# Block 1's share of the expert layer moved ahead: dots split in two, V rows weighed in strips beside the gate batches

**Profile.** The page is one execution under the profiler, slowest core; times in us unless marked ns, Lnnn a source line. Parts: engine busy times, 40 slices in busy tenths (PEclk is TensorE's granted clock), DMA queues, the critical chain, the costliest instruction groups (busy, mean ns, idle before and its releaser), DMA issues.

```text
span 2991.8 us, 25139 instructions
## 1 busy us (share of the span) xinstructions
PE 2453.1 (82%) x7931; PEld 1308.4 (44%) x7931; DVE 2306.4 (77%) x4807; ACT 481.4 (16%) x951; POOL 1556.8 (52%) x1312
## 2 busy tenths in 40 slices
PE   6999976779788896558999999999888898989400
PEld 3445633336333364555555555555444454444200
DVE  6034787897468278997999988888676887877998
ACT  1021133331232212552000000000000100000000
POOL 0000244370374475334666776667575666666774
PEclk9999988899899997889999999999999999999755
DMA  6124667692697899789999999999999999999996
GB/s 223 56 92 149 216 197 258 225 326 95 214 365 271 340 370 373 265 278 346 401 397 395 400 401 401 402 397 394 398 395 405 385 405 401 404 402 406 364 378 238
DMA packets 306675, 959.46 MB, mean 321 GB/s; under 512 B 28656, under 2 KB 83696, under 8 KB 305008
## 3 DMA queue, kind: packets, MB, share of 16 engines
q0 software_dynamic: 185472, 675.37, 59.1%
q1 hardware_dynamic: 114912, 246.44, 22.7%
q10 hardware_dynamic: 6160, 36.05, 3.3%
HBM read 920.00 MB, written 37.75 MB: 320 GB/s over the span
## 4 chain that ended last, share of the span: by engine, by line
PE 31%; DVE 27%; DMA 19%; POOL 13%; issue 6%; ACT 3%; DVEq 0%; SPq 0%; ACTq 0%
POOL arena L893 13%; DMA arena<-in_peer_u,arena 10%; PE bank L1309 7%; DVE arena L671 7%; DMA arena<-in_peer_v,arena 7%; DVE arena L590 6%; PE bank L1396 6%; PE bank L1404 6%; PE bank L1180 5%; DVE arena L739 2%; DVE arena L743 2%; DMA arena<-in_w_out 1%; PE bank L1262 1%; DVE arena L736 1%; PE bank L1316 1%
## 5 line engine op out<-in xcount | busy, mean ns | idle before, releaser
L893 POOL DMA_INDIRECT arena<-in_peer_u,arena x640 | 808.0, 1263 | 829.7 <-DVE arena L590 448.2
L893 POOL DMA_INDIRECT arena<-in_peer_v,arena x640 | 737.9, 1153 | 394.0 <-DVE arena L671 168.3
L590 DVE SCALAR_TENSOR_TENSOR arena<-arena 128x1024 f32<-128x1024 f32 x640 | 765.9, 1221 | 141.6 <-DMA arena<-in_peer_u,arena 137.5
L1396 PE MATMUL bank<-arena 128*128 128x384 f32 x2048 | 712.3, 503 | 72.8 <-DMA arena<-in_u_tiles 59.9
L671 DVE SCALAR_TENSOR_TENSOR arena<-arena 128x1024 f32<-128x1024 f32 x512 | 657.2, 1284 | 116.1 <-DMA arena<-in_peer_v,arena 76.9
L1404 PE MATMUL bank<-arena 128*128 128x512 f32 x1536 | 686.8, 597 | 13.5 <-DVE arena L754 13.5
L1396 PEld LDWEIGHTS bank<-arena 128*128 128x128 f32 x2048 | 402.3, 197 | 391.1 <-issue 94.2
L1404 PEld LDWEIGHTS bank<-arena 128*128 128x128 f32 x1536 | 293.4, 191 | 360.4 <-issue 328.6
L1130 ACT ACTIVATE arena<-bank 128x384 f32<-128x384 f32 x128 | 62.5, 491 | 1224.9 <-PE bank L1396 1178.9
L1309 PE MATMUL bank<-arena 128*128 128x384 f32 (+1 forms) x768 | 231.1, 455 | 2.5 <-issue 2.4
L1387 PE MATMUL bank<-arena 128*128 128x128 f32 x768 | 117.5, 316 | 75.2 <-ACT arena L1117 58.0
(11 more groups left out here) (139 smaller groups left out, 1855.6 us busy)
## 6 DMA issues: line engine op xcount, KB each, us to landing
arena<-in_u_tiles SPq DMA_DIRECT2D x128, 512.0 KB, 13.2
arena<-in_peer_v SPq DMA_DIRECT2D x128, 512.0 KB, 15.0
arena<-in_w_out SPq DMA_DIRECT2D x64, 512.0 KB, 4.4
arena<-in_wq_chunks SPq DMA_DIRECT2D x48, 512.0 KB, 3.6
gates_scratch<-arena ACTq DMA_DIRECT2D x12, 2048.0 KB, 7.9
arena<-gates_scratch SPq DMA_DIRECT2D x32, 768.0 KB, 20.8
arena<-in_w_in_chunks SPq DMA_DIRECT2D x24, 512.0 KB, 3.3
arena<-in_peer_u,arena POOLq DMA_INDIRECT x640, 12.1
```

The source lines that it names most:

```text
L590: dve.scalar_tensor_tensor(row, row, 1.0, x1_row(b), ALU.mult, ALU.mult, accum_out=into).then_inc(u_free, 1)
L893: pool.indirect_dma_start(g_rows[:, slot, :], None, table, bass.IndirectOffsetOnAxis(ap=indices, axis=0)).then_inc(g_loaded[slot], 16)
L1396: mm = pe.matmul(bank[:, j % 2, 0:DT], ut_ring[:, j % UT_RING, c, :], uqk[:, c, DENSE_FIRST * P:(DENSE_FIRST + DENSE) * P], start=(c == 0) ...
```

**Starting point.**

| | us |
|---|---|
| median of 3 runs | 2999.09 (2998.55 to 3003.69) |
| the profiled execution | 2993.81 |
| its span | 2991.8 |
| VectorE busy | 2306.4 (77%) |
| TensorE busy (matmuls) | 2453.1 (82%) |
| GpSimd busy | 1556.8 (52%) |
| moved by DMA | 959.46 MB, mean 321 GB/s |

**Task.**

```python
top_s, top_i = lax.top_k(scores, PEER_TOPK)              # per half of the key
best_s, best_pos = lax.top_k(cand_s, PEER_TOPK)          # of 256 candidates
expert_idx = jnp.take_along_axis(cand_i, best_pos, axis=-1)
gate = jax.nn.softmax(best_s, axis=-1)

def block_fn(args):                                      # 128 tokens
    xb, idx, g = args
    u_sel = u_table[idx]
    hid = jnp.einsum('td,thkd->thk', xb, u_sel)
    act = jax.nn.gelu(hid, approximate=False) * g
    v_sel = v_table[idx]
    return jnp.einsum('thk,thkd->td', act, v_sel)
```

**Modification.**

`LANE_BLOCKS` becomes blocks 0 and 1: block 1's V rows are gathered as strips and weighed by `lane_products(1)` on TensorE in the loop over the gate batches, and `add_row` for block 1 goes. 46 of block 1's dots run before `gates_of_part(0)`, beside the second queries, where 60 us of block 2 to 4's picks were; those picks move beside attention 6 and 7 (6.2 instead of 4.4 a share). The other 82 dots all run before the gate batches, beside the third queries, and the first picks of blocks 5 to 7 take the dots' place in the batches. The dense tiles wait for block 1's residual (`res_made`).

```diff
--- before.py
+++ after.py
@@ -51,7 +51,7 @@
 DVE_GATED = 4
 HOT_BANK = (0, 2)
 
-LANE_BLOCKS = PARTS[0][:1]
+LANE_BLOCKS = PARTS[0]
 W_RING = 3
 GATHER_RING = 10
 EARLY_RING = 4
@@ -69,6 +69,8 @@
 HIST = TOPK
 PIECES = 7
 HEADS_AHEAD = 3
+
+DOTS_AHEAD = 46
 
 
 def need(engine, semaphore, value):
@@ -350,7 +352,6 @@
 
             return [e for e, w in enumerate(W_ORDER) if w == (kind, k)][time] + 1
 
-        ADD_BLOCKS = (1,) + PARTS[2]
         LN2_ORDER = (0, 1, 5, 6, 7, 2, 3, 4)
 
 
@@ -363,7 +364,7 @@
         def lanes_of(b):
             return [("lane", b, 32 * j + t) for t in range(P // LANES) for j in range(LANES)]
 
-        ROWS = (u_of(0) + lanes_of(0) + u_of(1) + [("v", 1, k) for k in range(PICKS)]
+        ROWS = (u_of(0) + u_of(1, 0, DOTS_AHEAD) + lanes_of(0) + u_of(1, DOTS_AHEAD) + lanes_of(1)
                 + [("u", b, h * TOPK + k) for h in range(PEER_HEADS) for b in PARTS[2] for k in range(TOPK)]
                 + [("v", b, k) for b in PARTS[2] for k in range(PICKS)])
         row_number = {row: g for g, row in enumerate(ROWS)}
@@ -616,8 +617,9 @@
                     yield from pick_head(1, h)
 
             def dots_of_block_1():
-                for h in range(PEER_HEADS):
-                    yield from dots(1, h, hid_early[1])
+                for k in range(PICKS):
+                    dot(1, k, hid_early[1][:, k:k + 1])
+                    yield 1.31
 
             def act_early(b):
                 dve.wait_ge(hid_early_gelu, b + 1)
@@ -646,16 +648,17 @@
             for b in (2, 3, 4, 5):
                 attention(b, lambda share: early.fill(4.4 * share))
             early.finish()
+            block_1 = Filler(dots_of_block_1())
+            block_1.fill(1.31 * DOTS_AHEAD - 0.5)
             middle = Filler(middle_work())
-            middle.fill(60.0)
             gates_of_part(0)
             act_early(0)
-            attention(6, lambda share: middle.fill(4.4 * share), lambda: keep_indices(0, V_BANK))
-            attention(7, lambda share: middle.fill(4.4 * share))
+            attention(6, lambda share: middle.fill(6.2 * share), lambda: keep_indices(0, V_BANK))
+            attention(7, lambda share: middle.fill(6.2 * share))
             norm_1(BLOCKS - 1)
             middle.finish()
-            block_1 = Filler(dots_of_block_1())
-            block_1.fill(100.0)
+            block_1.finish()
+            act_early(1)
             gates_of_part(1)
 
 
@@ -666,22 +669,16 @@
                 rows = wait_row(dve, row)
                 need(dve, v_free, rank[row])
                 if k == 0:
-                    dve.wait_ge(res_init, ADD_BLOCKS.index(b) + 1)
-                weight = hid_early[1][:, k:k + 1] if b == 1 else hid_late[:, PARTS[2].index(b) * PICKS + k:PARTS[2].index(b) * PICKS + k + 1]
-                dve.scalar_tensor_tensor(res[b], rows, weight, res[b], ALU.mult, ALU.add).then_inc(v_free, 1)
-
-            def rows_of_block_1():
-                dve.wait_ge(act_early_ready, 2)
-                for k in range(PICKS):
-                    add_row(1, k)
-                    yield 1.37
+                    dve.wait_ge(res_init, PARTS[2].index(b) + 1)
+                n = PARTS[2].index(b) * PICKS + k
+                dve.scalar_tensor_tensor(res[b], rows, hid_late[:, n:n + 1], res[b], ALU.mult, ALU.add).then_inc(v_free, 1)
 
             def norm_2(b):
                 dve.wait_ge(ln_loaded[2], 32)
                 if b in LANE_BLOCKS:
                     dve.wait_ge(res_made, b + 1)
                 else:
-                    dve.wait_ge(v_free, (ADD_BLOCKS.index(b) + 1) * PICKS)
+                    dve.wait_ge(v_free, (PARTS[2].index(b) + 1) * PICKS)
                 n = norm_stats(res[b])
                 ended_in["var", b] = slot_now[0]
                 yield 1.6
@@ -693,10 +690,8 @@
                     yield from dots(b, h, hid_late[:, cols(r, PICKS)])
 
             def late_work():
-                rows = rows_of_block_1()
                 for h in range(HEADS_AHEAD):
-                    yield from picks_beside(pick_head(2, h), rows, PICKS // HEADS_AHEAD)
-                yield from rows
+                    yield from pick_head(2, h)
                 dve.wait_ge(x1_back[2], 48)
                 for h in range(HEADS_AHEAD, PEER_HEADS):
                     yield from picks_beside(pick_head(2, h), late_dots(h - HEADS_AHEAD), len(PARTS[2]) * TOPK)
@@ -727,6 +722,7 @@
             for r in range(2):
                 steps.link(dve.tensor_copy(pick_cols[:, r, :], pick_cols[:, r, :].bitcast(U32)))
             dve.tensor_copy(pick_cols[:, 2, :], gate_all[:, dense_picks]).then_inc(picks_split, 1)
+            keep_indices(1, SCORE_BANK)
             add_lanes(0)
             late = Filler(late_work())
             dve.wait_ge(picks_kept, 3)
@@ -742,9 +738,8 @@
                     n = t * BATCH + k
                     m = dve.tensor_scalar(key1_hot[:, slot, k], iota_k[:], pick_rows[:, 0, n:n + 1], pick_rows[:, 2, n:n + 1], ALU.is_equal, ALU.mult)
                 m.then_inc(key1_made, 1)
-                block_1.fill(1.4)
-            block_1.finish()
-            act_early(1)
+                late.fill(1.5)
+            add_lanes(1)
 
             for j in range(TILES):
                 slot_now[0] = j
@@ -757,7 +752,7 @@
                 late.fill(9.8)
             slot_now[0] = TILES
             late.finish()
-            dve.wait_ge(v_free, len(ADD_BLOCKS) * PICKS)
+            dve.wait_ge(v_free, len(PARTS[2]) * PICKS)
 
 
             tail = LN2_ORDER[4:]
@@ -1092,10 +1087,12 @@
             rsqrt_seed()
             x1_out(BLOCKS - 1)
             query_copies(2)
+            gelu_early(1)
             gate_exps(1)
             for r in range(3):
                 act.wait_ge(picks_turned, r + 1)
                 act.activation(pick_rows[:, r, :], bank[:, r, 0:DT], ACT.Copy).then_inc(picks_kept, 1)
+            keep_acts(1, Q_BANK[0])
 
             for t in range(BATCHES + 1):
                 if t < BATCHES:
@@ -1119,10 +1116,6 @@
                     if t % STAGE_BATCHES == STAGE_BATCHES - 1:
                         act.wait_ge(gates_copied, t + 1)
                         act.dma_start(g_dram[k].rearrange("p n t -> p (n t)"), stage[k % 2].rearrange("p n t -> p (n t)")).then_inc(gates_stored[k % 2], 16)
-
-            gelu_early(1)
-            act.wait_ge(lanes_done, P // LANES)
-            act.activation(res[1].rearrange("p (c n) -> p c n", c=DCH), x1_row(1), ACT.Copy, scale=ALPHA).then_inc(res_init, 1)
 
             for j in range(TILES):
                 act.wait_ge(hid_done, j + 1)
@@ -1375,8 +1368,10 @@
                 for b in range(DENSE):
                     mm = pe.transpose(bank[:, r, cols(b)], pick_cols[:, r, cols(b)], ident[:])
                 mm.then_inc(picks_turned, 1)
+            turn_early(1, Q_BANK[0], SCORE_BANK)
             pe.wait_ge(picks_kept, 3)
             pe.wait_ge(res_made, 1)
+            lanes = Filler(lane_products(1))
             for t in range(BATCHES):
                 slot = t % HOT_RING
                 pe.wait_ge(key2_ready, t + 1)
@@ -1386,8 +1381,13 @@
                 for k in range(BATCH):
                     mm = pe.matmul(bank[:, HOT_BANK[slot] + k // 4, cols(k % 4)], key2_hot[:, slot, k, :], key1_hot[:, slot, k, :], start=True, stop=True)
                 mm.then_inc(gates_done, 1)
+                lanes.fill(1.25)
+            lanes.finish()
 
             pe.wait_ge(gates_copied, BATCHES)
+            pe.wait_ge(res_made, 2)
+            pe.wait_ge(act_early_kept, 2)
+            pe.wait_ge(idx_early_kept, 2)
 
             def hidden_tile(j):
                 pe.wait_ge(ut_loaded[j % UT_RING], 16 * (j // UT_RING + 1))
```

**Effect.** The edit saved 0.8% of the run time.

The changed kernel took 2975.8 us (median of 4 runs, 2972.5 to 2978.6) against 2999.4 us for the kernel before: a ratio of 0.992, 95% interval 0.9906 to 0.9935. The change makes it faster, by 24 us or 0.8%, a fifth of what was forecast.

The account below looks back on a forecast made before the run. DMA was taken to bound the kernel from 1363 us on, at 394 to 399 GB/s. 2999 us less 168 saved plus 67 given back made 2898, and a little back at the draining end 2888 us; range 2845 to 2935.

Parts of the forecast that it names:

- DMA stays the bound: Last stage, from the first dense product: DMA still sets its length, so 67 MB less at 398 GB/s saves 168 us.
- 1450 us for the last stage: Length forecast for the last stage after the change, with 565 MB left to move and DMA as the bound.
- 1320 us of free-running work: Last stage: TensorE's tiles need some 1320 us at 10.3 us each, given as the reason DMA stays the bound.
- Attention 6 and 7: Attention stage: VectorE gets 60 us of picks, is idle 98 of 258 us, strips set the pace; +8 us.
- The stretched chain of attention: Danger in the attention stage: longer VectorE pieces stretch the serial chain by 30 us; part of the 3060 us slower case.
- Gate batches: Gate stage: strip products and DMA work rising to 95 MB make it 240 to 250 us, +47 us.
- The named danger: Gate batches: one stalled strip holds up a whole batch, 8 us each (384 us, +186); part of the 3060 us slower case.
- Ahead of the batches: Before the gate batches: five more dots and the gelu, no longer hidden, cost about 12 us; 46 early dots fit.
- another 10 us off: End of the kernel: a little comes back where it drains at 322 GB/s, taking the forecast from 2898 to 2888 us.
- 398 GB/s were forecast: Last stage: DMA rate at which 67 MB less was turned into 168 us; before, it ran at 394 to 399 GB/s.

**Why the prediction was wrong.**

The forecast was 2888 us (2845 to 2935), the measurement 2975.8. The direction was right and the work moved as described; the gain was 24 us instead of 111.

- **The step that failed: "DMA stays the bound" of the last stage (from the first dense product on), so that 67 MB less are 168 us less.** The stage got 111 us shorter, not 168. The bytes did go: the stage moved 566 MB, where 565 were forecast and 632 had been moved before. Until 2800 us the DMA was as full as before (392 to 402 GB/s, before 394 to 399). But the end passed from the gathered rows to TensorE's dense tiles: the last gathered row was weighed at 2861 us and the last tile's product started at 2951. From 2800 us on the DMA moved 32 MB, which take 80 us at 403 GB/s, in 177 us: 97 us stood open. Before it was 62 MB, 153 us' worth, in 192 us: 39 us open. The difference, 58 us, is the whole shortfall of this step.
- **What held the tiles back, and the main cause of the outcome: a rate written into VectorE's program.** Each tile is followed by 9.8 us of row work, some 7.2 rows. At a full DMA these rows and the tile's own data take 12.5 us, while TensorE could do a tile in 10.3. So the tiles trail while there are rows (12.5 us each between 2000 and 2500 us), and when the rows run out, eight to ten tiles are left, beside which the DMA moves 80 GB/s. With 9.0 in place of 9.8, one number, the changed kernel took 2921.3 us and its last row and last tile ended within 10 us of each other: the 54.5 us below 2975.8 are nearly the whole of this shortfall. The same number in the kernel before, where the rows end last, made it slower, 3033.4 us. So the forecast's 1450 us for the last stage was within reach (1462 us at 9.0), but not with the pacing that had been set for 128 rows more. The forecast took TensorE's tiles as 1320 us of free-running work at 10.3 us each, although they had already taken 1447 us before, and gave VectorE's pacing no term.
- **Not the cause: too few slots for U tiles.** TensorE's waits for them grew from 60 to 106 us. With a fourth slot they fell to 1 us and the time stayed at 2974.5 us, with 104.5 us of waits for VectorE's product instead.
- **Attention 6 and 7: 8 us forecast, 24.7 measured, and the reason failed too.** 60 us more of VectorE's picks beside them were to cost little, as VectorE had 98 us idle and the strips of block 0 were taken to set the pace. The stretched chain of attention had been named only as a danger. Idle time in a serial chain is not room: ScalarE's waits for VectorE's running sum rose from 37.9 to 77.5 us, and the first strips' indices were copied 7.7 us later. With the early dots and the picks put back where they were, the waits were 37.9 us again and the stage ended at 1024 instead of 1045 us.
- **Gate batches: +47 forecast, +59.7 measured.** The mechanism held: 371 GB/s at a DMA share of 0.97, 92 MB in 249 us, with 40 us in which TensorE waited for strips. The length forecast, 240 to 250 us, was met by the 249.9 from the first gate product to the first dense one. The term missed mostly by its base: it took 198 us for the stage before, whose first product started 8 us into that window, so that the stage was 190 us long. The named danger, a batch held up to 8 us by its strips, did not come: a batch took 5.2 us.
- **Ahead of the batches: +12 forecast, +11.5 measured.** The 46 dots fitted beside the second queries, whose last product starts at 758.7 us, 758.8 before.

In the two profiled executions the misses of 57, 17 and 13 us, less 0.5, make up the 86 us between the stages' forecast sum (-101 us) and the -15 us of the spans. The medians lie 24 us apart, 9 more than these two executions. And the 2888 us contain another 10 us off, because the end drained at 322 GB/s: no working gave that term its size and no run shows it; after the change the DMA moved 169 GB/s at the end.

The DMA rate itself was read rightly from rows: 398 GB/s were forecast, and from 1500 to 2800 us the changed kernel moved 400 in the mean. The Trainium skill's "HBM Reference", section "Specifications (TRN2)", gives about 358 GB/s as a core's share of its memory and says that a core that streams alone measures well above it. The trace agrees with the second part: this kernel runs on one core and holds 400 GB/s for over a thousand us.

**What to carry to other kernels.**

When two streams share a full resource and one engine's program interleaves them at a fixed ratio, taking work from one stream pays only until the other ends last; retune the ratio with the change, so that both end together. Ask of every stage what ends last after the change, and whether the shared resource is still full there. An engine's wait names the last link: before adding a buffer, follow the late transfer back through its queue to what held up its issue.

**What the runs showed of the hardware that was not expected.**

- A U tile's load of 512 KB issued right behind the 768 KB of gates could be used only 23 to 24 us after its issue (at 2771 and 2821 us of the changed kernel), with the DMA at 398 to 403 GB/s; the median landing over the kernel was 18.5 us, and 13.2 in the kernel before. Its issue took 5.5 to 6.5 us on SyncE, against 0.3 to 1.3 for the other U tiles between 2700 and 2860 us.
- Strips filled pauses between the gate products: TensorE's idle time before these fell from 75 to 14 us, and their own busy time from 117.5 to 101 us, at a granted clock of 0.90 in the stage instead of 0.86. So 102 us of strip products, with 40 us of waits of their own, lengthened the stage by only 60.
